# Another opening, the statistics' copy ahead of the log, and a square weight tile in the recurrent stage of a two-block transformer

## The edit

In the opening, only the identity of the constants is loaded ahead of the memory tokens; the other constants and x follow behind the third weight slot. The gains of the memory norms get a small tile of their own, loaded first on ScalarE's queue and turned on their own. The activations for the memory slots are made straight from PSUM, where the turned tokens lie, for both layers in turn, without a copy of the tokens in SBUF. Slot 0 multiplies all upper weights first and all lower weights after them; slots 1, 2 and 3 have x's turns, the token factors and the later vectors as hooks between their k steps. The squares' sums of the second half of the memory tokens move behind the first weight split, those of x behind the copy out of slot 0. ScalarE's wait for the two small tables in HBM moves to a later point of the first feed-forward.

Where statistics are due, `copy_out` copies the slot's product before the logarithm and not after it.

In the recurrent stage the weights of the sums become one square tile `hfull` of 128 by 128 for each half (its lower left quarter is set to zero once, in an earlier stage), so that the two matmuls with 64 columns become one with 128. ScalarE copies the two diagonal quarters and the cross tile, and evicts the slots of the recurrence's inputs (`hnat`), which VectorE did before.

```diff
@@ -270,7 +270,8 @@
...
         hm = at("hm", 24 * K, [P, DEPTH, KT, 2 * SEQ], F32R)
-        xm = at("xm", 56 * K, [P, KT, SEQ])
+        gmr = at("gmr", 56 * K, [16, P])
+        gmem = at("gmem", 57 * K, [P, 16])
         qm = at("qm", 64 * K, [P, DEPTH, 2, SEQ])
@@ -305,7 +306,7 @@
...
         hdiag = at("hdiag", 54 * K + 256, [P, 2, HD])
-        hrect = at("hrect", 54 * K + 768, [P, 2, HD])
+        hfull = at("hfull", 44 * K, [P, TT, P])
         hcross = at("hcross", 55 * K + 256, [P, P])
...
@@ -382,7 +384,6 @@
...
                 (0, R_MIX, 0, A["mix_norm_2"].rearrange("l (k p) -> (l k) p", p=P)),
-                (0, R_MEM, 0, A["mem_norm_2"].rearrange("l (k p) -> (l k) p", p=P)),
                 (0, R_KV, 0, A["kv_norm_2"].rearrange("(k p) -> k p", p=P)),
@@ -438,8 +439,8 @@
...
 
+            sp.dma_start(cst[:, C_ID:C_ID + P], C[:, C_ID:C_ID + P]).then_inc(id_in, 16)
             sp.dma_start(natl[:, 0], A["mem_2"][0].rearrange("(t p) d -> p t d", p=P)).then_inc(nat_in[0], 16)
-            sp.dma_start(cst[:, :], C[:, 0:C_SEG]).then_inc(cst_in, 16)
             for kind, *arg in PLAN:
@@ -457,9 +458,10 @@
...
                         load(n.g + s, (n.g + s) % RING, slot_sources(kind, arg[0] if arg else 0, s))
-                        if kind == "start" and s == 0:
+                        if kind == "start" and s == 2:
                             sp.dma_start(natl[:, 1], A["x"][0].rearrange("(t p) d -> p t d", p=P)).then_inc(nat_in[1], 16)
-                        if kind == "start" and s == 1:
+                            sp.dma_start(cst[:, C_BLK:C_SEG], C[:, C_BLK:C_SEG]).then_inc(cst_in, 16)
+                        if kind == "start" and s == 3:
                             sp.dma_start(hot[:, :], C[:, C_HOT:C_END]).then_inc(hot_in, 16)
@@ -772,27 +774,41 @@
...
 
-                    pe.wait_ge(cst_in, 16)
+                    pe.wait_ge(id_in, 16)
+                    pe.wait_ge(gmr_in, 16)
+                    nc.tensor.transpose(ps[:, 3, 0:16], gmr[:, :], ident[0:16, 0:16]).then_inc(gm_turned, 1)
                     pe.wait_ge(nat_in[0], 16)
-                    turn_in(0, 0)
-                    turn_in(0, 1)
-                    pe.wait_ge(gain_in, 16 * (len(vecs) + 3 - N_VEC))
-                    nc.tensor.transpose(ps[:, 3, 0:P], rows[:, 0, :], ident).then_inc(rows_turned, 1)
-                    turn_in(0, 2)
-                    turn_in(0, 3)
+                    for j in range(4):
+                        turn_in(0, j)
+                    pe.wait_ge(hi_done, 1)
                     n.h = 1
-                    slot(0, 0, 0, 0, hm[:, 0], waits=h_in)
-                    pe.wait_ge(cols_in, 1)
-                    pe.wait_ge(diag_ready, 1)
-                    fill(3)
-                    mm(ps[:, 3, :], one, diag[:, :, :].rearrange("p a n -> p (a n)"), start=True, stop=True).then_inc(filled[3], 1)
-                    pe.wait_ge(nat_in[1], 16)
-                    pe.wait_ge(x_ready, 4)
-                    for j in range(4):
-                        turn_in(1, j)
+                    for k in range(KT):
+                        h_in(k)
+                        for nt in range(2):
+                            upper(ps[:, nt, :], 0, k * SEQ + nt * P, hm[:, 0, k, :], k == 0)
+                    weights(0)
+                    for k in range(KT):
+                        for nt in range(2):
+                            last = lower(ps[:, nt, :], 0, k * SEQ + nt * P, hm[:, 0, k, :], k == KT - 1)
+                    last.then_inc(slot_done, 1)
+
+                    def turn_x():
+                        pe.wait_ge(gain_in, 16 * (len(vecs) + 3 - N_VEC))
+                        nc.tensor.transpose(ps[:, 3, P:2 * P], rows[:, 0, :], ident).then_inc(rows_turned, 1)
+                        pe.wait_ge(h_lo, 8)
+                        pe.wait_ge(nat_in[1], 16)
+                        for j in range(4):
+                            turn_in(1, j)
+
+                    def token_factors():
+                        pe.wait_ge(cols_in, 1)
+                        pe.wait_ge(cst_in, 16)
+                        pe.wait_ge(diag_ready, 1)
+                        fill(3)
+                        mm(ps[:, 3, :], one, diag[:, :, :].rearrange("p a n -> p (a n)"), start=True, stop=True).then_inc(filled[3], 1)
 
                     def later_vectors():
-                        pe.wait_ge(x_ready, 8)
+                        pe.wait_ge(x_ready, 4)
                         pe.wait_ge(vec_in, 16 * N_VEC)
@@ -800,15 +816,13 @@
...
 
-                    pe.wait_ge(drained[3], 1)
-                    token_slot(1, 1, 2, hm[:, 0], {5: later_vectors})
+                    token_slot(1, 1, 2, hm[:, 0], {5: turn_x})
                     n.h = 2
-                    slot(2, 2, 2, 2, hm[:, 1], waits=h_in)
-
-                    token_slot(3, 3, 2, hm[:, 1])
+                    slot(2, 2, 2, 2, hm[:, 1], hooks={4: token_factors}, waits=h_in)
+                    token_slot(3, 3, 2, hm[:, 1], {3: later_vectors})
                     n.h = 3
                     n.g = n.e = 4
-                    n.x = 8
+                    n.x = 4
                 elif kind == "stats":
@@ -1057,14 +1071,13 @@
...
                             pe.wait_ge(summed, e0 + 3 * (hh // 2) + 3)
-                            pe.wait_ge(hs_ready, hh + 1)
+                            pe.wait_ge(hs_ready, TT * (hh + 1))
                             b = sums_bank(hh)
...
                                 o = ps[:, b, (t + 1) * P:(t + 2) * P]
-                                mm(o[:, 0:HD], i_[0:HD], hdiag[0:HD, t, :], start=t == 0, stop=t == 0, skip_group_check=True)
-                                last = mm(o[:, HD:], i_, hrect[:, t, :], start=False, stop=t == 0, skip_group_check=True)
+                                last = mm(o, i_, hfull[:, t, :], start=t == 0, stop=t == 0, skip_group_check=True)
                                 if t:
@@ -1266,8 +1279,6 @@
...
 
-                if stats_due:
-                    mean_log()
                 if guard[c % 2]:
@@ -1277,6 +1288,7 @@
...
                 if stats_due:
+                    mean_log()
                     mean_root()
@@ -1365,6 +1377,7 @@
...
 
+            act_e.dma_start(gmr[:, :], A["mem_norm_2"].rearrange("l (k p) -> (l k) p", p=P)).then_inc(gmr_in, 16)
             act_e.wait_ge(zeroed, 3)
@@ -1372,35 +1385,45 @@
...
                 if kind == "start":
-                    def token_sums(i):
+                    def token_sums(i, ts=range(TT)):
                         act_e.wait_ge(nat_in[i], 16)
-                        for t in range(TT):
+                        for t in ts:
                             fn(junk[:, :], natl[:, i, t, :], ACT.Square, accum_out=ssq[:, 2 * i + t:2 * i + t + 1]).then_inc(ssq_done, 1)
...
 
-                    token_sums(0)
-                    act_e.wait_ge(cols_in, 1)
-                    norm_pair(0, R_MEM, 0, xm, hm[:, 0])
+                    def mem_pair(l, j):
+                        act_e.wait_ge(nat_turned, j + 1)
+                        if l:
+                            act_e.wait_ge(h_lo, j + 1)
+                        for i in range(2):
+                            k = 2 * j + i
+                            last = fn(hm[:, l, k, 0:SEQ], ps[:, 4 + j, i * SEQ:(i + 1) * SEQ], ACT.Copy,
+                                      scale=gmem[:, KT * l + k:KT * l + k + 1])
+                        last.then_inc(h_hi, 1)
+
+                    token_sums(0, range(1))
+                    act_e.wait_ge(gm_in, 1)
+                    for j in range(4):
+                        mem_pair(0, j)
                     split(0, 0)
-                    for j in range(1, 4):
-                        norm_pair(j, R_MEM, 0, xm, hm[:, 0])
+                    token_sums(0, range(1, 2))
                     split(1, 1)
+                    for j in range(4):
+                        mem_pair(1, j)
+                    split(2, 2)
+                    copy_out(0, 0, 0, 0)
                     token_sums(1)
...
                     fn(ssq[:, :], ssq[:, :], ACT.Exp, scale=-0.5).then_inc(ssq_done, 1)
-                    split(2, 2)
-                    copy_out(0, 0, 0, 0)
-                    guard[0] = (acc_free, 1)
-                    for j in range(4):
-                        norm_pair(j, R_MEM + KT, 0, xm, hm[:, 1])
                     split(3, 3)
...
                     token_out(1, 2, memv[:, 0], ssq)
-                    guard[1] = (acc_free, 2)
+                    guard[0] = (acc_free, 1)
+                    act_e.wait_ge(cols_in, 1)
                     for j in range(4):
-                        norm_pair(j, R_NORM, 4)
+                        norm_pair(j, R_NORM, 0)
                     copy_out(2, 2, 2, 2)
...
@@ -1436,8 +1459,6 @@
...
                         act_e.wait_ge(act_lo, q0)
-                    else:
-                        act_e.wait_ge(tab_out, 32)
 
@@ -1457,6 +1478,8 @@
...
```

(130 more changed lines are left out.)

## The program it belongs to

```python
def rms_norm_2(x, gain):
    x32 = x.astype(jnp.float32)
    y = x32 * lax.rsqrt(jnp.mean(x32 * x32, axis=-1, keepdims=True) + EPS)
    return (y * gain.astype(jnp.float32)).astype(x.dtype)

...
def hgrn2_recurrence(q, k, v, log_f):
    '''S_t = diag(f_t) S_{t-1} + k_t v_t^T (k_t = 1 - f_t), o_t = S_t^T q_t, chunkwise.
    q, k, log_f: (B, H, S, dk) float32; v: (B, H, S, dv) float32.'''
    b, h, s, dk = q.shape
    dv = v.shape[-1]
    n = s // CHUNK

    def to_chunks(t):
        return t.reshape(b, h, n, CHUNK, t.shape[-1]).transpose(2, 0, 1, 3, 4)

    qc, kc, vc = to_chunks(q), to_chunks(k), to_chunks(v)
    cum = jnp.cumsum(to_chunks(log_f), axis=-2)
    tri = jnp.tril(jnp.ones((CHUNK, CHUNK), dtype=bool))

    def step(state, inp):
        q_, k_, v_, c_ = inp
        diff = c_[:, :, :, None, :] - c_[:, :, None, :, :]
        decay = jnp.exp(jnp.where(tri[:, :, None], diff, -jnp.inf))
        scores = jnp.einsum('bhtd,bhsd,bhtsd->bhts', q_, k_, decay)
        o = (jnp.einsum('bhts,bhsv->bhtv', scores, v_)
             + jnp.einsum('bhtd,bhdv->bhtv', q_ * jnp.exp(c_), state))
        c_end = c_[:, :, -1, :]
        state = (jnp.exp(c_end)[..., None] * state
                 + jnp.einsum('bhsd,bhsv->bhdv', k_ * jnp.exp(c_end[:, :, None, :] - c_), v_))
        return state, o

    state0 = jnp.zeros((b, h, dk, dv), jnp.float32)
    _, o = lax.scan(step, state0, (qc, kc, vc, cum))
    return o.transpose(1, 2, 0, 3, 4).reshape(b, h, s, dv)

...
def memory_attention(qm_raw, mem_n, w_mem_kv, q_gain, k_gain):
    '''Cross-attention (MEM_HEADS heads, QK-norm) from frames into the memory tokens.'''
    kv = mem_n @ w_mem_kv
    km = rms_norm_2(split_heads(kv[..., :MEM_WIDTH], MEM_HEADS), k_gain)
    vm = split_heads(kv[..., MEM_WIDTH:], MEM_HEADS)
    qm = rms_norm_2(split_heads(qm_raw, MEM_HEADS), q_gain)
    logits = jnp.einsum('bhqd,bhkd->bhqk', qm, km).astype(jnp.float32) * (MEM_HEAD_DIM ** -0.5)
    p = jax.nn.softmax(logits, axis=-1)
    return merge_heads(jnp.einsum('bhqk,bhkd->bhqd', p.astype(vm.dtype), vm))

...
def second_block(...):
    ...
    for l in range(DEPTH):
        x = x + 0.5 * swiglu_2(rms_norm_2(x, ffn1_norm[l]), ffn1_w_gate[l], ffn1_w_up[l], ffn1_w_down[l])
        h = rms_norm_2(x, mix_norm[l])
        mem_n = rms_norm_2(mem, mem_norm[l])
        ...
            o = hgrn2_recurrence(split_heads(q, HG_HEADS), split_heads(1.0 - f, HG_HEADS),
                                 split_heads(i_raw.astype(jnp.float32), HG_HEADS),
                                 split_heads(jnp.log(f), HG_HEADS))
            main = merge_heads(rms_norm_2(o, hgrn_o_gain[l])) * jax.nn.silu(g_raw.astype(jnp.float32))
        ...
        mem_o = memory_attention(qm_raw, mem_n, w_mem_kv[l], mem_q_gain[l], mem_k_gain[l])
        mixed = jnp.concatenate([main.astype(x.dtype), mem_o.astype(x.dtype)], axis=-1)
        x = x + mixed @ w_out[l]
        ...
```

## Baseline

| | us |
|---|---|
| median of 3 runs (2329.34 to 2330.16) | 2329.6 |
| the profiled execution's own time | 2329.67 |
| its span in the profile | 2327.9 |
| TensorE busy | 2298.1 (99%) |
| TensorE weight load | 2003.5 (86%) |
| VectorE busy | 1692.3 (73%) |
| ScalarE busy | 1356.1 (58%) |
| GpSimd busy | 69.0 (3%) |

### One profiled run, no edit

One profiled execution on the slowest core, in us unless ns is written; L12 is line 12 of the kernel. 1 busy time (PEld: TensorE's weight loads), 2 busy tenths in 40 slices (PEclk: granted clock), 3 DMA queues, 4 the chain that ended last, 5 costly groups with the idle time before them and its releaser, 6 DMA issues.

```text
span 2327.9 us, 36294 instructions
## 1 busy us (share of the span) xinstructions
PE 2298.1 (99%) x14222; PEld 2003.5 (86%) x14222; DVE 1692.3 (73%) x2134; ACT 1356.1 (58%) x1666; POOL 69.0 (3%) x104
## 2 busy tenths in 40 slices
PE   7999999999999999999999999999999999999999
PEld 6888888988888888879888888988888888889888
DVE  6876678787667656777876777698876577777873
ACT  6554556575455545665654654665664665576652
POOL 3000011000000001000000000000000000000000
PEclk9999999999999999999999999999999999999999
DMA  6655555555555555445655555523555555544553
GB/s 212 204 181 194 178 172 152 181 180 189 182 193 185 185 190 183 154 158 172 198 185 187 188 186 185 177 92 112 183 189 190 181 190 189 208 145 145 181 193 133
DMA packets 344755, 411.93 MB, mean 177 GB/s; under 512 B 7748, under 2 KB 291606, under 8 KB 344512
## 3 DMA queue, kind: packets, MB, share of 16 engines
q1 hardware_dynamic: 340240, 399.30, 52.0%
q0 software_dynamic: 4176, 10.95, 1.8%
q10 hardware_dynamic: 224, 0.07, 0.0%
HBM read 409.08 MB, written 1.21 MB: 176 GB/s over the span
## 4 chain that ended last, share of the span: by engine, by line
PE 85%; DVE 7%; ACT 5%; issue 2%; DMA 1%; SPq 0%; ACTq 0%; DVEq 0%
PE ps L587 48%; PE ps L590 24%; DVE wlo L1831 3%; ACT whi L1233 1%; PE ps L631 1%; PE ps L633 1%; PE ps L632 1%; PE ps L615 1%; PE ps L616 1%; PE ps L617 1%; PE ps L745 1%; PE ps L727 1%; PE ps L758 1%; PE ps L946 1%; PE ps L947 1%
## 5 line engine op out<-in xcount | busy, mean ns | idle before, releaser
L587 PE MATMUL ps<-h,whi 128*128 128x512 f32 x3552 | 1124.1, 397 | 3.5 <-DVE accT L1840 1.8
L1831 DVE TENSOR_TENSOR wlo<-raw,whi 128x2048 fp32r<-128x2048 f32 x377 | 863.9, 2293 | 286.1 <-ACT whi L1233 285.3
L1233 ACT ACTIVATE whi<-raw 128x2048 fp32r<-128x2048 f32 x377 | 721.1, 1915 | 229.0 <-DMA raw<-in_ffn_w_down 160.4
L590 PEld LDWEIGHTS ps<-h,wlo 128*128 128x128 f32 x3552 | 666.3, 188 | 161.8
L590 PE MATMUL ps<-h,wlo 128*128 128x256 f32 x3552 | 702.7, 279 | 0.0
L587 PEld LDWEIGHTS ps<-h,whi 128*128 128x128 f32 x3552 | 539.3, 188 | 15.4 <-issue 9.8
L587 PE MATMUL ps<-act,whi 128*128 128x512 f32 x1408 | 444.6, 396 | 0.0
L1278 ACT ACTIVATE accT<-ps 128x512 f32<-128x512 f32 x239 | 142.3, 595 | 350.2 <-PE ps L590 350.1
L590 PEld LDWEIGHTS ps<-act,wlo 128*128 128x128 f32 x1408 | 264.7, 188 | 65.5
L1840 DVE TENSOR_TENSOR accT<-ps,accT 128x512 f32<-128x512 f32 x212 | 146.5, 691 | 187.4 <-ACT accT L1278 186.2
L590 PE MATMUL ps<-act,wlo 128*128 128x256 f32 x1408 | 278.3, 278 | 0.0
(11 more groups left out here) (395 smaller groups left out, 2386.6 us busy)
## 6 DMA issues: line engine op xcount, KB each, us to landing
raw<-in_ffn_w_gate SPq DMA_DIRECT2D x88, 1024.0 KB, 5.1
raw<-in_ffn_w_up SPq DMA_DIRECT2D x88, 1024.0 KB, 5.1
raw<-in_ffn_w_down SPq DMA_DIRECT2D x88, 1024.0 KB, 5.0
raw<-in_w_in SPq DMA_DIRECT2D x30, 1024.0 KB, 5.4
raw<-in_w_gate SPq DMA_DIRECT2D x24, 1024.0 KB, 5.2
raw<-in_w_in_a SPq DMA_DIRECT2D x13, 1024.0 KB, 5.1
raw<-in_w_branch SPq DMA_DIRECT2D x12, 1024.0 KB, 5.0
raw<-in_w_o SPq DMA_DIRECT2D x8, 1024.0 KB, 5.2
```

What stands on the lines that cost most here:

```text
L587: mm(dst, whi[:, r, col:col + P], rhs, start=first, stop=False, skip_group_check=True)
L590: return mm(dst[:, 0:SEQ], wlo[:, r, col:col + P], rhs[:, 0:SEQ], start=False, stop=last, skip_group_check=True)
L1233: fn(whi[:, gr % RING, :], raw[:, gr % RING, :], ACT.Copy).then_inc(hi_done, 1)
L1831: v.tensor_tensor(wlo[:, gr % RING, :], raw[:, gr % RING, :], whi[:, gr % RING, :].bitcast(F32), ALU.subtract)\
```

## On the chip

The edit hardly moved the run time (-0.28%).

The changed kernel takes 2323.06 us (median of 9 runs, 2322.45 to 2324.15) against 2329.59 us before (9 runs, 2329.09 to 2330.16): 6.5 us less, a ratio of 0.9972 with a 95% interval of 0.9963 to 0.9981. The forecast was 2320.9 us in a range of 2316.5 to 2326.5.

What follows compares the result with a forecast made beforehand. TensorE was taken as the bound, busy for 2298.1 of 2327.9 us. Opening -4.5, copy ahead of the log -1.6 and recurrent stage -2.6 sum to -8.7 us, giving 2320.9 us, range 2316.5 to 2326.5.

Steps and rivals of the forecast that it cites:

- The opening: First 60 us: slot 0 starts earlier and the token-factor wait falls away, less 0.6 us taken back: -4.5 us.
- the two levers it named: Opening: slot 0, needing only upper weights, starts 3.2 us earlier; TensorE's 1.9 us wait for the token factors falls away.
- The gain of 1.9 us for the factors: Opening: TensorE's 1.9 us wait for the token factors falls away, as x's turns and the factors lie inside later slots.
- a VectorE close behind: Opening: VectorE's splits for the first feed-forward end within about 1 us of TensorE's need; 0.6 us taken back.
- The copy ahead of the log: TensorE's five waits for VectorE's slot sum, 2.3 us: the copy it needs comes earlier by a logarithm, -1.6 us.
- The recurrent stage: Fewer, wider sum matmuls in six heads, -3 us, with 0.4 us taken back for new waits: -2.6 us.
- The first half of that step: Recurrent stage: four matmuls of 128 columns replace eight of 64, 0.5 us a head in six heads, -3 us.
- The second half: Recurrent stage: VectorE, busy 107 of 125 us, is relieved; ScalarE, at 85, gets the copies; 0.4 us for new waits.
- The strongest way to the other side: ScalarE's queue delays eviction and head tiles: 0.8 us in thirteen recurrent slots, opening gains 1 us; 2332 us; slower 0.05.

## Looking back

### Why the prediction was right in direction and size, and wrong in its parts

**The main cause.** The new opening makes the gain. Put alone into the kernel before, it took the time from 2329.9 to 2323.2 us, 6.7 us; the whole change took it from 2329.6 to 2323.1, 6.5 us. The first four slots are done at 41.9 us and not at 48.3.

**The opening was put at 4.5 us: right in the two levers it named, too small.** The forecast had slot 0 start at 12.7 us, 3.2 us earlier. It started at 13.58, 2.33 us earlier, since the memory tokens landed at 7.30 us in the profiled execution and not at the 5.9 us that the forecast carried over from the kernel before. (The new order issues their load at 1.18 us and not at 0.74, behind the identity's.) The eight scaled copies took 3.2 us and not the 3.8 that the forecast gave them, which made good some of it. The gain of 1.9 us for the factors came as forecast. Two terms were missed. The forecast took TensorE's work as unchanged in time; the same work took 34.59 us before and 32.12 after, 2.5 us less. At 26.8 to 30.2 us, behind TensorE's idle time, the kernel before ran at a granted clock of 0.50, and x's sixteen turns took 3.27 us there; as a hook inside slot 1 they ran at full clock in 1.91. That is 1.4 of the 2.5 us; slot 0's own products are 0.45 (7.71 us of work before, 7.26 after), and the rest lies in smaller pieces. And 0.6 us were kept back for a VectorE close behind, which did not delay TensorE: it had no wait between 13.6 us and the end of the opening. The ledger is 3.9 us of idle time and 2.5 us of slow work, together 6.4. That both levers act was tried on the changed kernel: with slot 0 waiting for its lower weights again it took 2325.7 us, and with x's turns and the factors between the slots again 2330.8 us, with a wait of 4.3 us and the two matmuls of the factors at 2.05 us instead of 1.02.

**The copy ahead of the log was put at 1.6 us, and was worth about 0.3 to 0.4 by the traces.** The forecast read TensorE's five waits, 2.3 us together, as waits for the copy. The waits are still there, 2.3 us in five places, with either order. The 0.3 to 0.4 us come from comparing the slots' ends in kernels with the copy first and in one with the opening alone; no kernel had the copy's new place alone. Why shows in ScalarE's and VectorE's timelines ahead of one of them. Before:

```profile
494.95 0.46 ACT L1245 ACTIVATE rstd<-ps,epsc 128x256 f32<-128x256 f32 x1
495.31 0.59 ACT L1278 ACTIVATE accT<-ps 128x512 f32<-128x512 f32 x1
...
495.08 2.29 DVE L1831 TENSOR_TENSOR wlo<-raw,whi 128x2048 fp32r<-128x2048 f32 x1 [1.81 <-ACT whi L1233]
497.29 0.69 DVE L1840 TENSOR_TENSOR accT<-ps,accT 128x512 f32<-128x512 f32 x1
```

and in the changed kernel:

```profile
488.52 0.58 ACT L1289 ACTIVATE accT<-ps 128x512 f32<-128x512 f32 x1
489.00 0.47 ACT L1258 ACTIVATE rstd<-ps,epsc 128x256 f32<-128x256 f32 x1
...
488.65 2.29 DVE L1876 TENSOR_TENSOR wlo<-raw,whi 128x2048 fp32r<-128x2048 f32 x1 [1.81 <-ACT whi L1246]
490.86 0.68 DVE L1885 TENSOR_TENSOR accT<-ps,accT 128x512 f32<-128x512 f32 x1
```

The copy was done at 495.90 before, 1.4 us ahead of VectorE's addition, because VectorE was still at the lower part of a slot, which waits 1.81 us for the upper part. Now it is done at 489.10, 1.8 us ahead. The addition follows the split in both kernels at the same distance, 2.21 us. The other four waits look alike: the copy was done 1.4 to 1.6 us ahead of the addition before, and 1.6 to 1.8 us ahead of it in the changed kernel. At two of the five no statistics are taken, so there the change moves nothing. In none of them was the copy what came last. The step that failed was to name the copy as the releaser from a row that names only the addition.

**The recurrent stage was put at 2.6 us and gave 0.2.** The first half of that step held, and was put too small: for a head, eight matmuls of 64 columns had taken 1.37 us and four of 128 columns take 0.50, which saves 0.87 us and not the 0.5 of the forecast. The forecast had put the new ones at 0.2 us each, read from x's turns, which ran at a granted clock of 0.50; they take 0.125. TensorE's work in the stage fell by 3.85 us. The second half failed: VectorE was called relieved. It was given less to do (109.3 to 103.1 us in the stage), but also a wait for ScalarE's eviction of the inputs, 6.5 us in three places, and TensorE's idle time rose by 3.65 us. One of the three, in ScalarE's timeline of the changed kernel:

```profile
1528.39 1.28 ACT L1237 ACT_TABLE_LOAD   x1
1529.68 0.63 ACT L1699 ACTIVATE hlf<-hlf 128x512 f32<-128x512 f32 x1
1530.22 0.82 ACT L1714 ACTIVATE hnat<-ps,rstd 128x256 f32<-128x256 f32 x2
```

and in VectorE's, first of the changed kernel, then with the eviction back on VectorE:

```profile
1527.30 1.09 DVE L2397 TENSOR_TENSOR hD<-hD,hq 128x896 f32<-128x896 f32 x1
1531.27 0.06 DVE L2486 MEMSET tick<- 128x1 f32 x1 [2.88 <-ACT hnat L1714]
1531.34 1.09 DVE L2395 TENSOR_TENSOR hxk<-hD,hk 128x896 f32<-128x896 f32 x1
```

```profile
1526.15 1.09 DVE L2390 TENSOR_TENSOR hD<-hD,hq 128x896 f32<-128x896 f32 x1
1527.16 0.87 DVE L2478 TENSOR_SCALAR hnat<-ps,rstd 128x256 f32<-128x256 f32 x2
1527.94 1.08 DVE L2388 TENSOR_TENSOR hxk<-hD,hk 128x896 f32<-128x896 f32 x1
```

VectorE saves 0.87 us of work and stands still for 2.88 us, with the head's next tile behind the wait. That VectorE does nothing else meanwhile agrees with the Trainium skill, "PSUM — Partial Sum Buffer", section "Engine vs sequencer instructions", by which the queues of ScalarE, VectorE and GpSimd are strictly first in, first out. With the eviction back on VectorE and all else kept, the stage took 122.06 us instead of 125.57, and the kernel 2319.4 us instead of 2323.1. With the eviction kept on ScalarE but ahead of the table load and the logarithm the stage took 123.84 us and the kernel 2321.8. So the eviction's move costs about 3.5 us, and what is left of the change in the stage gains about as much: 125.77 us before, 122.06 with the square tile, its copies on ScalarE and the copy ahead of the logarithm. The square tile was not tried without the copy's new place; with the opening alone, which has neither, the stage took the 125.77 us of the kernel before.

**The strongest way to the other side** named just this: ScalarE's in-order queue delays the eviction behind the logarithm. It happened in three slots of the thirteen, and gave back the stage's gain, not more: TensorE's idle time there rose by 3.65 us, where this way had 0.8 us in each of thirteen slots, 10.4 us. Its 2332 us are also not what its terms come to: 2329.6 - 1 for the opening, - 1.6 and - 2.6 for the other parts, + 10.4 make 2334.8 us.

The total came within 2.2 us of the forecast by luck in part: 1.9 us too little at the opening made up for half of the 1.2 us too much at the copy and 2.4 us too much at the recurrent stage together. The last feed-forward gave back 0.6 us more, behind a weight load that came later against TensorE's work (ScalarE waited 2.55 us for it and not 1.85); why it did stays open.

### What to carry to other kernels

Moving work off a busy engine only helps if that engine need not wait for the result in order: compare the 0.87 us saved with the 2.88 us wait that it brings, and look at what stands ahead of the moved work in the other queue. Before a wait is put down to one input of the instruction that released it, look at what that instruction itself came behind. And idle time of TensorE early in a kernel can cost twice, once as the wait (1.92 us here) and once as a stretch at half clock behind it (3.4 us at a granted clock of 0.50); the same work inside a running slot paid neither here.

### What the runs showed of the hardware

- One load of 1 MB at the kernel's start (the memory tokens) landed at 6.45 to 7.47 us in the six profiled executions of kernels with the same first loads. In the five of them where slot 0 starts on its upper weights alone, its first product came 6.3 to 6.4 us behind the landing, at 12.85 to 13.87 us.
- The granted clock reads 1.00 in the kernel before when slot 0 starts, yet there its products of 512 columns came slower than later: a pair of them started every 1.28 us (17.35, 18.63, 19.91 us), and every 0.70 us from 20.66 us on. In the kernel with the eviction ahead of the logarithm it reads 1.00 over all of slot 0 too, while its sixteen upper products took 6.74 us and not 5.53. A granted clock of the first 20 us should be checked against the distances of matmuls.
- A table load of ScalarE took 1.28 us, and the logarithm behind it started at once (1528.39 + 1.28 = 1529.67, start at 1529.68). The Trainium skill, "ScalarE: Activation LUTs", section "What ACT_TABLE_LOAD costs", has about 1283 ns for the load, which agrees, and about 1380 ns for a drain beside it, which these rows do not show.
- A float32 matmul of 64 columns cost no less than one of 128 here: eight of 64 columns, in pairs that change between 64 and 128 rows of weights, were issued in 1.37 us (1533.01 to 1534.38 us, 0.17 each), and the four of 128 columns that replace them in 0.50 us (1526.79 to 1527.29 us, 0.125 each).
